# First chunk's input in four buffers loaded first, its norm's roots on ScalarE, its rotation's sums on VectorE, conv matrices built later

**Trace summary.** The page is one execution under the profiler, slowest core; times in us unless marked ns, Lnnn a source line. Parts: engine busy times, 40 slices in busy tenths (PEclk is TensorE's granted clock), DMA queues, the critical chain, the costliest instruction groups (busy, mean ns, idle before and its releaser), DMA issues.

```text
span 1555.2 us, 28243 instructions; the slowest of 8 cores (1541.7 to 1555.2 us)
## 1 busy us (share of the span) xinstructions
PE 1195.4 (77%) x8584; PEld 505.8 (33%) x8584; DVE 991.6 (64%) x1340; ACT 942.4 (61%) x1519; POOL 629.6 (40%) x662
## 2 busy tenths in 40 slices
PE   0366887887977578887987878868978878868775
PEld 0232343333434243332432422423423423322232
DVE  1424445455463245887887887878878878878622
ACT  0023345445453335787787787887787787889632
POOL 2112143152242223454454454444544444545476
PEclk9998899999999698998998998989989979978798
DMA  9930061250323805010010010010010010000056
GB/s 155 169 87 28 20 196 35 51 179 21 97 84 83 191 28 123 1 29 1 1 29 1 2 28 1 2 28 1 1 28 1 2 28 1 2 1 1 1 181 197
DMA packets 58240, 82.31 MB, mean 53 GB/s; under 512 B 15568, under 2 KB 44496, under 8 KB 58096
## 3 DMA queue, kind: packets, MB, share of 16 engines
q1 hardware_dynamic: 40640, 61.29, 13.3%
q0 software_dynamic: 17456, 19.23, 8.6%
HBM read 70.26 MB, written 20.45 MB: 58 GB/s over the span
## 4 chain that ended last, share of the span: by engine, by line
PE 40%; DVE 19%; issue 16%; ACT 12%; POOL 7%; DMA 3%; SPq 2%; DVEq 1%; POOLq 0%; ACTq 0%
PE ps L780 8%; DVE arena L1257 7%; PE ps L611 7%; PE ps L773 4%; PE ps L859 4%; PE ps L818 3%; ACT ps L1050 3%; ACT arena L1037 3%; PE ps L839 3%; PE ps L847 3%; DVE arena L1127 3%; ACT arena L1044 2%; DMA arena<-x 2%; SPq L413 2%; POOL arena L586 2%
## 5 line engine op out<-in xcount | busy, mean ns | idle before, releaser
L571 POOL TENSOR_TENSOR arena<-arena 128x512 f32<-128x512 f32 (+1 forms) x352 | 413.6, 1175 | 444.9 <-DVE arena L1248 264.4
L1257 DVE TENSOR_TENSOR arena<-arena,ps 128x1024 bf16<-128x1024 f32 (+1 forms) x352 | 394.2, 1120 | 40.2 <-ACT ps L1050 33.2
L1248 DVE SCALAR_TENSOR_TENSOR arena<-arena 128x512 f32<-128x512 f32 (+1 forms) x352 | 252.9, 718 | 62.7 <-ACT arena L1037 60.6
L1050 ACT ACTIVATE ps<-ps 128x512 f32<-128x512 f32 (+1 forms) x352 | 191.2, 543 | 157.8 <-DVE arena L1257 89.9
L1037 ACT ACTIVATE arena<-ps 128x1024 f32<-128x1024 f32 (+1 forms) x288 | 265.2, 921 | 0.0
L780 PE MATMUL ps<-arena 128*128 128x512 bf16 (+1 forms) x832 | 208.8, 379 | 47.3 <-DVE arena L1145 14.0
L1044 ACT ACTIVATE arena<-arena 128x512 bf16<-128x512 f32 (+1 forms) x352 | 205.6, 584 | 7.2 <-POOL arena L571 7.0
L611 PE MATMUL ps<-arena 128*128 128x512 bf16 (+3 forms) x840 | 178.1, 364 | 37.1 <-DVE arena L1127 17.0
L839 PE MATMUL ps<-arena 128*128 128x512 bf16 (+1 forms) x352 | 137.7, 391 | 70.7 <-ACT arena L1044 70.0
L859 PE MATMUL ps<-arena 128*64 128x256 bf16 (+1 forms) x1408 | 147.3, 289 | 13.8 <-DVE arena L1257 12.4
L818 PE MATMUL ps<-arena 64*128 64x256 bf16 (+1 forms) x1408 | 141.3, 282 | 2.2 <-ACT arena L1037 1.5
(11 more groups left out here) (109 smaller groups left out, 1414.7 us busy)
## 6 DMA issues: line engine op xcount, KB each, us to landing
arena<-x SPq DMA_DIRECT2D x32, 512.0 KB, 5.6
arena<-w POOLq DMA_DIRECT2D x13, 1024.0 KB, 16.2
hd<-arena SPq DMA_DIRECT2D x17, 512.0 KB, 2.7
arena<-hd SPq DMA_DIRECT2D x16, 512.0 KB, 4.4
out<-arena SPq DMA_DIRECT2D x16, 512.0 KB, 4.7
arena<-arena SPq DMA_DIRECT2D x32, 135.0 KB, 3.4
arena<-wout POOLq DMA_DIRECT2D x2, 2048.0 KB, 27.3
x1d<-arena SPq DMA_DIRECT2D x12, 256.0 KB, 2.9
```

Of the source, the lines that this page charges most:

```text
L571: e.tensor_tensor(out=sx[g % 2][:, :, c0:256], in0=e_sb[g % 4][:, :, 0, c0:256], in1=e_sb[g % 4][:, :, 1, c0:256], op=ALU.add).then_inc(s_ ...
L1050: e.activation(out=bank(5).rearrange('p (s q) -> p s q', s=2)[:, :, c0:256], in_=bank(4).rearrange('p (s q) -> p s q', s=2)[:, :, c0:256], ...
L1248: e.scalar_tensor_tensor(out=eb[:, :, 1, c0:256], in0=eb[:, :, 0, c0:256], scalar=1.0, in1=eb[:, :, 1, c0:256], op0=ALU.add, op1=ALU.mult) ...
L1257: e.tensor_tensor(out=a_sb[g % 3][:, :, :, c0:256], in0=e_sb[g % 4][:, :, :, c0:256], in1=X.unsqueeze(2).to_broadcast([128, 2, 2, 256 - c0 ...
```

**Starting point.**

- median of 3 runs: 1556.52 us (1555.84 to 1557.04)
- the profiled execution: 1556.86 us; span of its slowest core 1555.2 us
- spans of the 8 cores: 1541.7 to 1555.2 us
- busy share: PE 77%, DVE 64%, ACT 61%, POOL 40%
- stretch 12 to 43 us: PE 0.00 us busy, DVE 5.88, ACT 3.52, POOL 8.83; DMA 166 GB/s
- stretch 43 to 62 us: PE 4.43 us busy, DVE 7.27, ACT 2.30, POOL 2.20; DMA 192 GB/s
- stretch 62 to 85 us: PE 12.33 us busy, DVE 13.92, ACT 1.10, POOL 4.12; DMA 97 GB/s
- stretch 85 to 105 us: PE 18.82 us busy, DVE 2.65, ACT 5.17, POOL 1.03; DMA 78 GB/s

**Computes.**

```python
def rms_norm(x, g):
    xf = x.astype(jnp.float32)
    y = xf * lax.rsqrt(jnp.mean(xf * xf, axis=-1, keepdims=True) + NORM_EPS)
    return (y * g.astype(jnp.float32)).astype(x.dtype)

def apply_rope(x, pos):
    ...
    return jnp.concatenate([x1 * cos - x2 * sin, x2 * cos + x1 * sin], axis=-1).astype(x.dtype)

def swa_conv_mixer(h, pos, w_in, sinks, conv_w, conv_b, ln_g, ln_b, w_pw2, w_out):
    q, k, v, g_a, glu_in, g_b = _split(h @ w_in, AB_SPLITS)
    q = apply_rope(q.reshape(b, l, SWA_HEADS, HEAD_DIM), pos)
    k = apply_rope(k.reshape(b, l, SWA_KV_HEADS, HEAD_DIM), pos)
    a = sliding_window_sink_attention(q, k, v, sinks).reshape(b, l, SWA_WIDTH) * jax.nn.silu(g_a)
    u = glu_in[..., :CONV_CHANNELS] * jax.nn.sigmoid(glu_in[..., CONV_CHANNELS:])
    c = jax.nn.silu(layer_norm(causal_depthwise_conv(u, conv_w, conv_b), ln_g, ln_b))
    c = (c @ w_pw2) * jax.nn.silu(g_b)
    return jnp.concatenate([a, c], axis=-1) @ w_out

# layer 0: h = h + rms_norm(swa_conv_mixer(rms_norm(h)))
# layer 1: h = h + rms_norm(stick_breaking_mixer(rms_norm(h)))
```

**Change tried.** The first four blocks get buffers of their own (the two input buffers and two of the three that hold residuals later) and semaphores of their own, and their loads are the first four that are issued, ahead of the small vectors, the rotary tables and the gain row. Their inverse roots are computed on ScalarE as exp(-0.5 ln(mean + eps)), right behind each square; GpSimd does it from block 4 on. The rotation's sums of the first chunk are done on VectorE. GpSimd's memsets and the load of the masks come after the second of six weight loads. The convolution matrices are built on VectorE in slots 10 to 25 of the first chunk's projections.

```diff
--- before.py
+++ after.py
@@ -298,6 +298,7 @@
         cs = A.f32(2 * 512).rearrange('p (k n) -> p k n', k=2)
         masks = A.bf16(256)
         hres = [A.f32(D) for _ in range(3)]
+        xfirst = [xin[0], xin[1], hres[1], hres[2]]
         ptmp = [A.f32(512) for _ in range(2)]
         xs1 = [A.bf16(D) for _ in range(2)]
         x1s = [A.bf16(D) for _ in range(2)]
@@ -333,6 +334,7 @@
         d_w0 = [sem('d_w0_%d' % i) for i in range(len(W0_PARTS))]
         d_wpw2, d_wout0, d_wout1, d_out = sem('d_wpw2'), sem('d_wout0'), sem('d_wout1'), sem('d_out')
         d_w1 = [sem('d_w1_%d' % i) for i in range(2)]
+        d_xf = [sem('d_xf%d' % i) for i in range(4)]
         d_xin = [sem('d_xin%d' % i) for i in range(2)]
         d_hl = [sem('d_hl%d' % i) for i in range(3)]
         d_hs = [sem('d_hs%d' % i) for i in range(3)]
@@ -384,9 +386,11 @@
             def load_x(b):
                 if b == 0:
                     sp_.wait_ge(s_zx, 1)
-                    e.dma_start(out=xin[0][PAD:128, :], in_=meta_d).then_inc(d_xin[0], 16)
+                    e.dma_start(out=xin[0][PAD:128, :], in_=meta_d).then_inc(d_xf[0], 16)
+                elif b < 4:
+                    e.dma_start(out=xfirst[b], in_=x_d[(b - 1) * 128:b * 128, :]).then_inc(d_xf[b], 16)
                 elif b < NB:
-                    sp_.wait_ge(s_xs, b - 1)
+                    sp_.wait_ge(s_xs, b - 1 if b >= 6 else b - 3)
                     e.dma_start(out=xin[b % 2], in_=x_d[(b - 1) * 128:b * 128, :]).then_inc(d_xin[b % 2], 16)
 
             def load_residual(b):
@@ -394,6 +398,7 @@
                     sp_.wait_ge(s_zh, 1)
                     e.dma_start(out=hres[0][PAD:128, :], in_=meta_d).then_inc(d_hl[0], 16)
                 else:
+                    sp_.wait_ge(s_xs, 4)
                     sp_.wait_ge(s_xs1, b - 2)
                     sp_.wait_ge(d_hs[b % 3], 16 * (b // 3))
                     e.dma_start(out=hres[b % 3], in_=x_d[(b - 1) * 128:b * 128, :]).then_inc(d_hl[b % 3], 16)
@@ -413,14 +418,17 @@
                         e.dma_start(out=ustack[32 * s:32 * s + 32, q:16:4, 0:nt - lo + 28],
                                     in_=ubuf[32 * q:32 * q + 32, :, s:s + nt - lo + 28]).then_inc(d_us, 16)
 
-            load_x(0)
-            load_x(1)
+            for b in (1, 2, 3, 0):
+                load_x(b)
             e.dma_start(out=vecs, in_=vecs_d).then_inc(d_vecs, 16)
             load_tables(0)
             e.dma_start(out=rows, in_=rows_d[:, R_GPOST0:R_GPOST0 + D]).then_inc(d_rows, 16)
             for it, s in ITS:
                 for b in ahead(it, s, 0):
-                    load_x(b + 2)
+                    if b < 2:
+                        load_x(b + 4)
+                    elif b >= 4:
+                        load_x(b + 2)
                 if it < NCH - 2 and in_slot(it, s - 1, 'q', 3):
                     load_tables(it + 2)
                 if it < NCH - 1 and in_slot(it, s - 1, 'a', 3):
@@ -466,11 +474,12 @@
             e.dma_start(out=cst, in_=cst_d[:, 0:NCB]).then_inc(d_cst, 16)
             for i, (a, z) in enumerate(W0_PARTS):
                 e.dma_start(out=w0[:, :, a * 128:z * 128], in_=w0_r[:, :, a * 128:z * 128]).then_inc(d_w0[i], 16)
-            e.memset(mhalf, -0.5).then_inc(s_mh, 1)
-            e.memset(kT[:, 0:PAD], 0.0).then_inc(s_zk, 1)
-            e.memset(ubuf, 0.0).then_inc(s_halo, 1)
-            e.memset(mixT[:, :, 0:PAD], 0.0).then_inc(s_zm, 1)
-            e.dma_start(out=masks, in_=cst_d[:, D_L0M:D_L0M + 256]).then_inc(d_mask, 16)
+                if i == 1:
+                    e.memset(mhalf, -0.5).then_inc(s_mh, 1)
+                    e.memset(kT[:, 0:PAD], 0.0).then_inc(s_zk, 1)
+                    e.memset(ubuf, 0.0).then_inc(s_halo, 1)
+                    e.memset(mixT[:, :, 0:PAD], 0.0).then_inc(s_zm, 1)
+                    e.dma_start(out=masks, in_=cst_d[:, D_L0M:D_L0M + 256]).then_inc(d_mask, 16)
             e.dma_start(out=wpw2, in_=wpw2_d.rearrange('(k p) n -> p k n', p=128)).then_inc(d_wpw2, 16)
             e.dma_start(out=wout0, in_=wout0_d.rearrange('(k p) n -> p k n', p=128)).then_inc(d_wout0, 16)
             po.wait_ge(s_mh, 1)
@@ -504,8 +513,6 @@
                                 in0=og[:, 0:4 * w].rearrange('p (i q) -> p i q', i=4),
                                 in1=den[:, 0:4 * w].rearrange('p (i q) -> p i q', i=4), op=ALU.mult).then_inc(s_mixa, 1)
 
-            inverse_rms(0)
-            inverse_rms(1)
             for it, s in ITS:
                 if 0 <= it < NCH:
                     b0, nb, lo, nt = dims(it)
@@ -535,7 +542,7 @@
                         e.tensor_tensor(out=rs1[:, b:b + 1], in0=rs1[:, b:b + 1], in1=mhalf, op=ALU.pow).then_inc(s_rs1, 1)
                 for kind, i in MAIN[it][s]:
                     c = it + 1
-                    if kind in 'kq':
+                    if kind in 'kq' and c >= 1:
                         b0, nb, lo, nt = dims(c)
                         r = 5 * c + (0 if kind == 'k' else i + 1)
                         po.wait_ge(s_rope, r + 1)
@@ -546,7 +553,8 @@
                             dst = qTs[c % 2][:, i, lo:nt]
                         e.tensor_tensor(out=dst, in0=ropeA[:, 0:nt - lo], in1=ropeB[:, 0:nt - lo], op=ALU.add).then_inc(s_radd, 1)
                 for b in ahead(it, s, 2):
-                    inverse_rms(b)
+                    if b >= 4:
+                        inverse_rms(b)
                 if (it, s) == (NCH - 1, 0):
 
                     po.wait_ge(s_pgb, 4 * NCH)
@@ -899,8 +907,17 @@
             def square(b):
                 ac.wait_ge(*squared[-1])
                 squared.append((s_sq, b + 1))
-                ac.wait_ge(d_xin[b % 2], 16 * (b // 2 + 1))
-                e.activation(out=junk, in_=xin[b % 2], func=AF.Square, scale=1.0 / 32.0, accum_out=ss0[:, b:b + 1]).then_inc(s_sq, 1)
+                if b < 4:
+                    ac.wait_ge(d_xf[b], 16)
+                else:
+                    ac.wait_ge(d_xin[b % 2], 16 * (b // 2 - 1))
+                e.activation(out=junk, in_=xfirst[b] if b < 4 else xin[b % 2], func=AF.Square, scale=1.0 / 32.0,
+                             accum_out=ss0[:, b:b + 1]).then_inc(s_sq, 1)
+                if b < 4:
+                    ac.wait_ge(s_sq, b + 1)
+                    e.activation(out=rs0[:, b:b + 1], in_=ss0[:, b:b + 1], func=AF.Ln, bias=EPS).then_inc(s_me, 1)
+                    ac.wait_ge(s_me, b + 1)
+                    e.activation(out=rs0[:, b:b + 1], in_=rs0[:, b:b + 1], func=AF.Exp, scale=-0.5).then_inc(s_rs, 1)
 
             def out_square(n, half, bk, junk_):
                 ac.wait_ge(s_op, 2 * n + half + 1)
@@ -1071,7 +1088,7 @@
             def scale_block(b):
                 dv.wait_ge(s_rs, b + 1)
                 dv.wait_ge(s_xT, b - 1)
-                e.tensor_scalar(out=xs[b % 2], in0=xin[b % 2], scalar1=rs0[:, b:b + 1], scalar2=None, op0=ALU.mult).then_inc(s_xs, 1)
+                e.tensor_scalar(out=xs[b % 2], in0=xfirst[b] if b < 4 else xin[b % 2], scalar1=rs0[:, b:b + 1], scalar2=None, op0=ALU.mult).then_inc(s_xs, 1)
 
             def scale_out(n, banks, ptmp_):
 
@@ -1127,6 +1144,12 @@
                     m_ = e.tensor_tensor(out=ropeB[32 * q:32 * q + 32, 0:n], in0=bank(bk)[src:src + 32, 0:n],
                                          in1=cs[src:src + 32, 1, lo:lo + n], op=ALU.mult)
                 m_.then_inc(s_rope, 1)
+                if c == 0:
+
+                    dv.wait_ge(s_rope, r + 1)
+                    dv.wait_ge(s_zk, 1)
+                    dst = kT[:, lo:lo + n] if r == 0 else qTs[0][:, r - 1, lo:lo + n]
+                    e.tensor_tensor(out=dst, in0=ropeA[:, 0:n], in1=ropeB[:, 0:n], op=ALU.add).then_inc(s_radd, 1)
 
             def gained(dst, bk, gcol):
                 return e.tensor_tensor(out=dst, in0=bankbf(bk).rearrange('p (k n) -> p k n', k=8),
@@ -1179,13 +1202,7 @@
 
             e.memset(xin[0], 0.0).then_inc(s_zx, 1)
             e.memset(hres[0], 0.0).then_inc(s_zh, 1)
-            dv.wait_ge(d_cst, 16)
             dv.wait_ge(d_vecs, 16)
-            for g in range(16):
-                w = V_CW + 8 * g
-                e.scalar_tensor_tensor(out=cw[:, g, :, :], in0=id32.unsqueeze(1).to_broadcast([128, 8, 32]), scalar=0.5,
-                                       in1=vecs[:, w:w + 8].unsqueeze(2).to_broadcast([128, 8, 32]), op0=ALU.mult,
-                                       op1=ALU.mult).then_inc(s_cw, 1)
             scale_block(0)
             for it, s in ITS:
                 if 0 <= it < NCH:
@@ -1236,6 +1253,14 @@
                     main_work(it, s, kind, i)
                 for b in ahead(it, s, 1):
                     scale_block(b)
+                if it < 0 and 10 <= s < 26:
+
+                    dv.wait_ge(d_cst, 16)
+                    g = s - 10
+                    w = V_CW + 8 * g
+                    e.scalar_tensor_tensor(out=cw[:, g, :, :], in0=id32.unsqueeze(1).to_broadcast([128, 8, 32]), scalar=0.5,
```

(2 more changed lines are left out.)

**After the run.** Run time went down by 1.6%.

| | before | after |
|---|---|---|
| median | 1556.78 us (1555.84 to 1573.81, 4 runs) | 1533.14 us (1531.77 to 1534.49, 4 runs) |
| ratio | | 0.984 (95% interval 0.9802 to 0.9878) |
| span of the profiled execution's slowest core | 1555.2 us | 1532.8 us |
| first input projection, median of the 8 cores | 61.0 us | 30.4 us |
| first attention product | 121.2 us | 95.9 us |

Three of the four times before lie between 1555.84 and 1557.04 us.

What follows compares the result with a forecast made beforehand. The kernel was taken as bound by a serial chain before the first projection; 28 to 30 us there and 3 from rotations, less 2 to 4 at block 6, summed to 28 to 29 us less: 1528 us, range 1520 to 1537.

Steps and rivals of the forecast that it cites:

- The rotation's sums: Five rotations of the first chunk: lose GpSimd's 1.03 us and hand-overs for some 0.5 us on VectorE, 3 us in all.
- a serial chain: Before the first projection at 61.62 us: a serial chain, not an engine, binds, and everything later hangs on that start.
- The start of the first projection: First input projection: at 32 to 34 us instead of 61.62, 28 to 30 us earlier.
- The small vectors: Start of the kernel: behind three blocks of 512 KB they land at 18 to 20 us instead of 11.84.
- The roots: First four blocks on ScalarE: about 2.1 us per block with the square, the last root at about 30 us.
- The two activations: Per block on ScalarE: two small activations within about 2.1 us including the square, after a table load of 1.28 us.
- The wait for block 6: At 112.89 us before, 5.00 us: now falls where output weights still load, may grow by 2 to 4 us.
- The matrices' 5.5 us: Building of the convolution matrices: their 5.5 us go into VectorE's idle time.
- The weights holding: Input weights: last part comes at about 63 us, needed at about 70, so it barely holds.
- The four buffers and the early loads: Start of the kernel: all four blocks and the vectors in flight from the first microseconds; no separate size given.

**Why the prediction held, and which terms were off.**

**The cause.** The main part of the gain is that the first four inverse roots no longer stand in GpSimd's program behind its weight issues. In the kernel before, GpSimd issues three weight parts at once, idles 6 to 14 us ahead of each later one and is through with its issues at 41.3 us; until then VectorE has nothing to scale. Its rows before:

```profile
19.25 0.89 POOL L468 DMA_DIRECT2D arena<-w  x1 [14.21 <-issue]
26.14 0.87 POOL L468 DMA_DIRECT2D arena<-w  x1 [6.01 <-issue]
33.35 0.88 POOL L468 DMA_DIRECT2D arena<-w  x1 [6.34 <-issue]
...
40.44 0.89 POOL L475 DMA_DIRECT2D arena<-wout  x1 [2.12 <-issue]
41.41 0.22 POOL L480 TENSOR_SCALAR arena<-arena 128x1 f32<-128x1 f32 x1
```

With the roots alone moved to ScalarE, on the kernel before, the time fell from 1556.1 to 1536.84 us (ratio 0.9878), against 0.9833 for the whole change beside it on the same chip; with them alone put back on GpSimd in the changed kernel it was 1551.89 us (0.9975), and the first scaling came at 44.1 us instead of 17.4. Most of the 24 to 26 us hangs on this one part (19 of them in either test).

**Where and how much.** The forecast was 1528 us with 1520 to 1537; measured were 1533.14 and, in a second series, 1530.05 us. That a serial chain sets the time there, and that an earlier start moves the rest with it, held: 30.6 us gained at the first projection were 25.3 at the first attention and 22.4 at the last matmul.

**The start of the first projection** was forecast at 32 to 34 us and came at 30.4 (median of the cores), and that it came so near is luck, out of errors of opposite sign (the single times are those of the slowest core). The small vectors were put at 18 to 20 us behind three large blocks; they landed at 14.65. The roots were put at 2.1 us per block (measured 1.63), the last at about 30 us (measured 22.66), but it was then taken that the last block's scaling follows at once. In VectorE's program the scaling of a block stands behind the gain of the one before it, which waits for the transposes; the scalings come every 3.15 to 3.48 us, the last at 27.67.

**The two activations.** Logarithm and exponential on ScalarE took 0.20 us each, with no table load between them. The Trainium skill, page "ScalarE: Activation LUTs", section "Table sets: the hidden batching unit", says that one set holds both functions; by that, the trace agrees. There is no new load elsewhere either (27 loads on the slowest core of each kernel): before, the set loaded first served the exponential and the gate's tanh and the second load of 1.28 us came at the first SiLU; now it comes at the first tanh (52.48 us), and the first SiLU needs none.

**The rotation's sums** were forecast to give 3 us through their shorter duration. From the first projection to block 4's transposes the traces give 44.10 us after (31.16 to 75.26) against 46.72 before (61.62 to 108.34), so 2.6. But the forecast's reason was incomplete: once the projections start at 30 us, sums on GpSimd would wait for its weight issues too. With them put back the second rotation started at 48.19 us instead of 39.02. The forecast left this out; even so they are worth only 2.5 us at the first attention (98.4 against 95.9 us), because the delay moves the copies and block 6 out of the output weights' way (the wait for block 6 is 5.93 us there instead of 13.29).

**The wait for block 6** is the term that was mis-sized. It was to grow by 2 to 4 us and grew by 8.2, from 5.14 to 13.29 (medians of the cores); this is most of the 5 us between the forecast and 1533 (the first projection gave 1.6 us more than the 29 forecast, and 2.9 us were lost behind the first attention). The forecast saw that the output weights would still be loading, and counted the block alone. Ahead of the block in its queue are 16 copies of the convolution's input, and these are what met the weights: 7.2 us each to landing instead of 2.4. The block itself was issued at 76.95 us, when the weights had all but landed, and stood behind the copies: its issue came 2.9 us after its buffer was free and its data 10.2 us after that, against 0.2 and 4.9 before (medians of the cores). With the output weights issued after block 7's root instead, the copies took 2.3 us, the wait was 6.1, the first attention came at 88.5 instead of 95.9 us, and the kernel took 1526.79 us (ratio 0.981 against 0.984, with overlapping intervals). With the measured terms the sum is 30.6 + 2.6 - 8.2 = 25.0 us, and the traces show 25.3 at the first attention. The Trainium skill, page "DMA: Bandwidth & Descriptors", section "Issuing engines are not separate DMA queues", says that transfers of all issuers interleave on the same engines; by that, these runs agree, since the weights come from GpSimd and the copies and the block from SyncE.

**The matrices' 5.5 us** were forecast to go into VectorE's idle time, and did: the 16 pieces were built between 53.62 and 75.3 us, while TensorE ran projections from 53.17 to 75.42 us without a gap.

**The weights holding.** The last input-weight part was forecast at 63 us and needed at 70. It was issued at 38.26 us and took 22.5 us to landing, so it came at about 60.8; no projection waited for it.

**The four buffers and the early loads** were seen as the second half of the gain. They are not: with blocks 2 and 3 sent through the two input buffers again the kernel took 1532.53 us (0.9849), as the whole change. Three blocks ahead of the small vectors instead of one delay the first scaling from 13.1 to 17.4 us (medians of the cores), which is nearly what their earlier landing gives back. Loading the four blocks into their own buffers but behind the vectors was not tried. What the roots alone (first projection at 36.3 us) lack against the two-buffer kernel (31.5) lies in the other parts: with the matrices still built first, the first root was there at 14.67 us and its scaling started at 16.94, right behind them, and the vectors landed at 11.54 instead of 9.33 us. No run takes the later matrices back alone.

**What stays open.** Between the first and the last output product of layer 0 the kernel after takes 375.5 us (376.0 in its second profile) against 373.0 before, with cores from 370.7 to 378.5 before and 372.9 to 382.6 after, at a median granted clock of 0.92 in both. The kernel with the roots alone moved and the one with all but the roots changed have 376.0 us too, so no single part of the change is needed for it; whether the one profile before was a short one stays open.

**What to carry to other kernels.**

Look at what stands ahead of a small, urgent operation in the same engine's program: a weight issue ahead of which the engine stands idle holds up every instruction behind it, and a 0.2 us operation on another engine can be worth 1.2% of the kernel. When a head start is gained, ask what the earlier work will now meet: here it ran into a 2 MB load that nobody needed for another 80 us, and it gave back 8 us until that load was moved. More buffers help only if what they load was the last thing to be waited for: here they brought about 1 us.

**What the runs showed of the hardware.**

- GpSimd's issue of a weight part takes 0.9 us, but in the kernel before it stood idle 14.21, 6.01 and 6.34 us ahead of the fourth, fifth and sixth. From the fourth on its program advances as the transfers land: the first four parts land (issue plus time to landing) at 18.9, 25.9, 33.0 and 40.2 us, and the fourth, fifth and sixth part and the output weights are issued at 19.25, 26.14, 33.35 and 40.44. In the kernel after, the first four land at 20.4, 30.5, 38.0 and 45.2 us and the same issues come at 20.74, 30.80, 38.26 and 45.59.
- Sixteen copies of 107 KB take 2.3 to 2.4 us each to landing with nothing large beside them, and 7.2 us when a 2 MB load is landing as they are issued; for a block behind them in the queue the wait was 13.3 us instead of 5.1 (medians of the cores).
- Two more blocks of 512 KB ahead of the 81 KB of small vectors in one queue delay what waits for them by 4.3 us: the first scaling came at 17.4 us instead of 13.1 (medians of the cores).
